# Two-layer encoder on one core: attention's small products in one place of each step, loads spread, local heads on all 128 rows

**Profile.** One profiled execution on the slowest core, in us unless ns is written; L12 is line 12 of the kernel. 1 busy time (PEld: TensorE's weight loads), 2 busy tenths in 40 slices (PEclk: granted clock), 3 DMA queues, 4 the chain that ended last, 5 costly groups with the idle time before them and its releaser, 6 DMA issues.

```text
span 2657.2 us, 32612 instructions
## 1 busy us (share of the span) xinstructions
PE 2489.5 (94%) x11608; PEld 1998.2 (75%) x11608; DVE 1418.5 (53%) x2845; ACT 830.3 (31%) x1711; POOL 1626.1 (61%) x2884
## 2 busy tenths in 40 slices
PE   8988898999999999899999999989999999998996
PEld 6766676877877778677777887767777777887885
DVE  4345635555655385145556375165655637466556
ACT  1124314444442121035453121044444411321221
POOL 6842365555655778666566677654555567786873
PEclk9988898999999999999999999989999999999998
DMA  6632223332322223433232323522332222333331
GB/s 193 190 84 76 79 77 102 84 96 76 95 72 69 90 72 118 115 84 104 86 90 73 95 80 103 137 82 83 88 88 76 72 72 80 109 106 99 99 95 64
DMA packets 347281, 249.17 MB, mean 94 GB/s; under 512 B 37291, under 2 KB 306927, under 8 KB 347119
## 3 DMA queue, kind: packets, MB, share of 16 engines
q1 hardware_dynamic: 321792, 211.01, 26.7%
q10 hardware_dynamic: 25327, 36.07, 5.2%
HBM read 226.32 MB, written 20.71 MB: 93 GB/s over the span
## 4 chain that ended last, share of the span: by engine, by line
PE 75%; DVE 14%; ACT 4%; DMA 3%; issue 2%; POOL 1%; ACTq 1%; SPq 0%; DVEq 0%
PE psum L769 45%; PE psum L996 13%; PE psum L864 6%; PE psum L819 3%; PE psum L797 3%; PE psum L850 2%; DVE conv L1402 2%; DVE room L1271 2%; DVE conv L1380 1%; ACT conv L1188 1%; DVE x_res L1551 1%; DMA w_raw<-in_w_in 1%; DVE hid L1407 1%; POOL w_lo L748 1%; DVE x_res L1586 1%
## 5 line engine op out<-in xcount | busy, mean ns | idle before, releaser
L745 POOL CAST w_hi<-w_raw 128x256 fp32r<-128x256 f32 x1440 | 562.2, 432 | 994.7 <-DMA w_raw<-in_w_up 527.0
L748 POOL TENSOR_TENSOR w_lo<-w_raw,w_hi 128x256 fp32r<-128x256 f32 x1440 | 1083.7, 783 | 0.0
L769 PE MATMUL psum<-x_hi,w_hi 128*128 128x512 f32 x2048 | 847.9, 414 | 40.2 <-POOL w_lo L748 19.8
L769 PE MATMUL psum<-x_hi,w_lo 128*128 128x512 f32 x2048 | 815.4, 398 | 0.0
L769 PE MATMUL psum<-x_lo,w_hi 128*128 128x512 f32 x2048 | 814.5, 398 | 0.0
L769 PEld LDWEIGHTS psum<-x_hi,w_hi 128*128 128x128 f32 x2048 | 394.9, 193 | 135.6 <-POOL w_lo L748 24.3
L996 PE MATMUL psum<-hid,w_hi 128*128 128x512 f32 x1408 | 452.2, 402 | 17.7 <-DVE x_res L1586 12.4
L769 PEld LDWEIGHTS psum<-x_hi,w_lo 128*128 128x128 f32 x2048 | 394.0, 192 | 87.7
L769 PEld LDWEIGHTS psum<-x_lo,w_hi 128*128 128x128 f32 x2048 | 395.0, 193 | 73.2 <-issue 1.7
L1380 DVE SCALAR_TENSOR_TENSOR conv<-psum,prm_all,conv 128x511 f32<-128x511 f32 x176 | 131.8, 749 | 463.5 <-ACT conv L1188 463.4
L996 PEld LDWEIGHTS psum<-hid,w_hi 128*128 128x128 f32 x1408 | 254.9, 190 | 76.3 <-DVE hid L1407 13.0
(11 more groups left out here) (126 smaller groups left out, 2265.8 us busy)
## 6 DMA issues: line engine op xcount, KB each, us to landing
w_raw<-in_w_up SPq DMA_DIRECT2D x176, 512.0 KB, 3.8
w_raw<-in_w_down SPq DMA_DIRECT2D x88, 512.0 KB, 3.7
w_raw<-in_w_in SPq DMA_DIRECT2D x36, 512.0 KB, 3.9
w_raw<-in_w_o SPq DMA_DIRECT2D x32, 512.0 KB, 4.1
qk_scratch<-stage_qk SPq DMA_DIRECT2D x48, 256.0 KB, 3.5
q_stack<-qk_scratch ACTq DMA_DIRECT2D x72, 128.0 KB, 2.7
k_stack<-qk_scratch ACTq DMA_DIRECT2D x36, 256.0 KB, 4.8
w_raw<-in_w_in SPq DMA_DIRECT2D x16, 384.0 KB, 3.5
```

Source lines behind the costliest of these rows:

```text
L745: nc.gpsimd.tensor_copy(w_hi[:, slot, cut], w_raw[:, slot, cut]).then_inc(s["w_high"], 1)
L748: i = nc.gpsimd.tensor_tensor(w_lo[:, slot, cut], w_raw[:, slot, cut], w_hi[:, slot, cut].bitcast(F32), ALU.subtract)
L769: mm = nc.tensor.matmul(o, w, v[:, k, :], start=(k == 0 and w is wh and v is x_hi[h]), stop=(k == KT - 1 and w is wl))
```

**Starting point.**

- time, median of 3 runs: 2650.52 us (2649.97 to 2664.36)
- profiled execution: 2659.14 us, span 2657.2 us
- busy: TensorE, VectorE, ScalarE, GpSimd: 2489.5, 1418.5, 830.3, 1626.1 us
- granted TensorE clock, mean: 0.971
- attention pass (0,0): 156.3 to 309.4 us
- attention pass (0,1): 417 to 822 us
- attention pass (1,0): 1143.3 to 1437.4 us
- attention pass (1,1): 1736.2 to 2117.3 us

**Reference program.**

```python
# local heads: 6 query heads of 64, 2 key/value heads; chunks of 64 see themselves and the chunk before
logits = einsum('bcqkgd,bcjkd->bckgqj', qc, kb) * HEAD_DIM ** -0.5 + bias
p = softmax(concatenate([where(valid, logits, NEG_INF), sink_logit], -1))[..., :-1]
oa = einsum('bckgqj,bcjkd->bcqkgd', p, vb)
# difference heads: 6 heads, two maps of 32 each, value width 64; chunks see all chunks up to their own
logits = einsum('bqhtd,bkhtd->bhtqk', qblk, k) * B_QK_DIM ** -0.5 + bias
p = softmax(where(mask, logits, NEG_INF))
ob = einsum('bhqk,bkhe->bqhe', p[:, :, 0] - lam * p[:, :, 1], v)
...
x = layer_norm(ALPHA * x + concatenate([oa, ob, oc], -1) @ w_o[l], ...)
x = layer_norm(ALPHA * x + conv_gated_mlp(x, w_up[l], conv_w[l], conv_b[l], w_down[l]), ...)
```

**Change tried.** Five things change.

1. `attend` puts three events of a step next to each other, in the order AV of unit u-4, AT of unit u-3, A1 of unit u, then AW of u-1 and, in half 1, A2 of u. Before, it was A1 of u, AW of u-1, AV of u-3, A2 of u, AT of u-2.
2. `share` gives A1, AT and AW nothing (but for the first A1), so no dense piece comes between the three; the dense pieces go ahead of AV, and ahead of A2.
3. The local heads' scores run over all 128 rows. `k_a` gets two copies, `k_a[:, a, :]`, in which the other key head's rows are zero (cleared once); the queries are taken with all rows, so the other head's queries meet zeros. A copy holds the half's 512 keys and the 128 ahead of them. `keys_of_a` fills it with two copies in half 1 and four in half 0, where there was one.
4. VectorE clears the unseen 64 columns of a local tile's logits, and the sums of all blocks run over 128 rows.
5. `load_head` takes a range of its six loads. ScalarE issues two of them after each of the first three local units that follow the head's global ones, and the near table after the third.

```diff
@@ attend
-    for u in range(UNITS + 3):
+    for u in range(UNITS + 4):
+        if u >= 4:
+            out.append(("AV", l, h, u - 4))
+        if 3 <= u < UNITS + 3:
+            out.append(("AT", l, h, u - 3))
         if u < UNITS:
             out.append(("A1", l, h, u))
         if 1 <= u <= UNITS:
             out.append(("AW", l, h, u - 1))
-        if u >= 3:
-            out.append(("AV", l, h, u - 3))
         if u < UNITS and h == 1 and unit_of(u)[0] == "b":
             out.append(("A2", l, h, u))
-        if 2 <= u < UNITS + 2:
-            out.append(("AT", l, h, u - 2))
@@ share
-    if kind in ("A1", "A2", "AW"):
-        wide = width_of(e[2], e[3])[1] / HALF
-        both = 2 if kind == "A1" and e[2] == 0 and unit_of(e[3])[0] == "b" else 1
-        return 0.4 + 0.6 * wide * both + 4.0 * (kind == "A1" and e[3] == 0)
+    if kind == "A1" and e[3] == 0:
+        return 5.0
+    if kind == "AV":
+
+        h, u = e[2], e[3] + 4
+        wide = width_of(h, min(u, UNITS - 1))[1] / HALF
+        return 1.6 + 1.2 * wide if u < UNITS and not (h == 1 and unit_of(u)[0] == "b") else 1.2 + 1.2 * wide
+    if kind == "A2":
+        return 0.8 + 1.2 * width_of(e[2], e[3])[1] / HALF
+    if kind in ("A1", "AT", "AW"):
+        return 0.0
...
-    return {"AV": 0.9, "AT": 0.8, "CW": 1.0, "V": 0.5, "MR": 2.0, "LM": 2.0, "LE": 2.0, "LF": 1.5}.get(kind, 1.0)
+    return {"CW": 1.0, "V": 0.5, "MR": 2.0, "LM": 2.0, "LE": 2.0, "LF": 1.5}.get(kind, 1.0)
@@ encoder
-        k_a = sb("k_a", S)[:, :]
+
+        k_a = sb("k_a", 2 * (HALF + P))[:, :].rearrange("p (a s) -> p a s", a=2)
...
+        def keys_of_a(e, copy):
+
+            for a in range(2):
+                rows = slice(HD * a, HD * (a + 1))
+                if e[2] == 0:
+                    copy(k_a[rows, a, 0:P], ring_bank(e)[rows, HALF - P:])
+                i = copy(k_a[rows, a, P:], ring_bank(e)[rows, :])
+            return i
@@ scores_of
-                    rows = slice(HD * (head // PAIRS), HD * (head // PAIRS) + HD)
-                    queries, keys = q_a[h][rows, head % PAIRS, :], k_a[rows, :]
+
+                    queries, keys = q_a[h][:, head % PAIRS, :], k_a[:, head // PAIRS, :]
+                first = lo * P if kind == "b" else (lo - h * HT + 1) * P
...
-                                          keys[:, lo * P + c:lo * P + to], start=True, stop=True)
+                                          keys[:, first + c:first + to], start=True, stop=True)
@@ sums
-                    seen = slice(unseen(h, u) if b == 0 else 0, P)
-                    mm = nc.tensor.matmul(ring_bank(e)[:, 0:HD], turned_w[h][seen, b * P:(b + 1) * P],
-                                          v_all[seen, lo + b, at:at + HD],
+                    mm = nc.tensor.matmul(ring_bank(e)[:, 0:HD], turned_w[h][:, b * P:(b + 1) * P],
+                                          v_all[:, lo + b, at:at + HD],
@@ scalar, attention
-                    load = last_of_head(e)
-                    if load and load[0] == "stacks":
-                        load_head(h, load[1])
-                        load_near(h, load[1])
-                    elif load:
-                        load_table(h, load[1])
+
+                    n = u % (2 * HT) - HT
+                    if n >= 0 and head_of_b(u) + 1 < B_HEADS and n < 3:
+                        load_head(h, head_of_b(u) + 1, range(2 * n, 2 * n + 2))
+                        if n == 2:
+                            load_near(h, head_of_b(u) + 1)
+                    elif n == HT - 1 and last_of_head(e):
+                        load_table(h, last_of_head(e)[1])
@@ vector
+                    if skip:
+                        nc.vector.memset(dst[:, 0:skip], 0.0)
...
+            for a in range(2):
+                nc.vector.memset(k_a[HD * (1 - a):HD * (2 - a), a, :], 0.0)
```

More of the change, by code:

```diff
@@ L69, in unit_of, with head_of_b @@
     return kind, head if kind == "b" else head // 2 + PAIRS * (head % 2), t
+def head_of_b(u):
+    return u // (2 * HT)
 def project(l, h):
@@ L1022, in constants, with load_head @@
                 act.dma_start(m_b, mask_b[:, :]).then_inc(s["small"], 16)
-            def load_head(h, head):
+            def load_head(h, head, parts=range(6)):
                 p, j = divmod(head, 2)
[L1027 to L1030, removed]
-                        act.dma_start(stack[QK * g:QK * (g + 1), :, 0:cut.stop - cut.start].bitcast(F32),
-                                      src.rearrange("(m r) c -> r m c", m=2)).then_inc(s["stacked"], 16)
+                for n in parts:
+                    v, g = divmod(n, 3)
+                    stack, cut = ((q_stack, slice(h * HALF, (h + 1) * HALF)), (k_stack, slice(0, (h + 1) * HALF)))[v]
+                    src = qk_dram[v, p, STACKED[v][g], 2 * j * QK:2 * (j + 1) * QK, cut]
+                    act.dma_start(stack[QK * g:QK * (g + 1), :, 0:cut.stop - cut.start].bitcast(F32),
+                                  src.rearrange("(m r) c -> r m c", m=2)).then_inc(s["stacked"], 16)
             def load_near(h, head):
@@ L1122, in _ @@
                         act.wait_ge(s[r + "_full"], after(e, r + "_full"))
-                        nc.scalar.copy(k_a[:, h * HALF:(h + 1) * HALF], ring_bank(e)).then_inc(s[r + "_free"], 1)
+                        i = keys_of_a(e, nc.scalar.copy)
+                        i.then_inc(s[r + "_free"], 1)
                 elif kind == "V":
@@ L1481, in _ @@
                         dve.wait_ge(s[full(e)], after(e, full(e)))
-                        nc.vector.tensor_copy(k_a[:, h * HALF:(h + 1) * HALF], ring_bank(e)).then_inc(s[free(e)], 1)
+                        i = keys_of_a(e, nc.vector.tensor_copy)
+                        i.then_inc(s[free(e)], 1)
                     elif what == "aq2" and l == 0:
```

**Outcome.** The edit saved 3.9% of the run time.

The changed kernel took 2555.86 us (2540.17 to 2561.2 in 4 runs), beside 2652.55 for the kernel before on the same chip: a ratio of 0.9613, 95% interval 0.9572 to 0.9653. In a second set it was 2547.77 beside 2661.50, 0.9571 (0.9530 to 0.9612). So 97 to 114 us went, where 83 had been forecast; 2568 us lies 12 above the first median and 20 above the second, and the range held both. The terms behind that number were less good than the number.

The account below looks back on a forecast made before the run. TensorE's own work was taken as the bound. 73 direct + 28 waits + 5 - 8 loads - 3 additions = 95, less 12 = 83 us, so 2576 us profiled, 2568 at the runs' median; range 2532 to 2614.

Parts of the forecast that it names:

- What bounds the kernel: Whole kernel: TensorE's own work, 75% of the chain, so a microsecond taken from it is worth nearly one.
- Rows: Local heads on 128 rows: sums 0.79 to 0.45 us, scores 0.73 to 0.33; 28.5 and 38 us saved.
- the conversion's 12: Taken off 95 us: half of the first pass's 18 us direct saving, and some 3 us for waits growing elsewhere.
- Small products together: Attention steps: putting sums directly before transposes saves 0.05 us a merge, 6 us in all.
- Order and waits: Attention passes: sums wait 20 us less for ScalarE's copy, scores 8 less for VectorE; 28 us, bounds 0 and 59.
- Loads spread: A head's seven DMA issues on ScalarE, spread over three steps: 8 us lost against some 5 won.
- Late loads: Rival at the first scores of 20 heads: loads land late; 5.5 us a head would give 2678 us; chance 0.03.
- Small additions: 84 clearings on VectorE, 6 to 10 us mostly hidden, and extra key copies: 3 us lost together, bounds 0 and 14.
- The clock in bursts: Rival: 48 bursts of small products in second-half passes slow TensorE's clock, costing 84 us: 2652 us; chance 0.04.
- The sum: Whole kernel: 73 + 28 + 5 - 8 - 3 = 95 us, less 12 makes 83 us saved.
- direct saving: TensorE's own work: 28.5 us from local sums, 38 from local scores, 7 from merges; 73 us.
- the forecast: Main case for the whole kernel: 2545 to 2600 us, likeliest 2568; chance 0.62.

Follow-up runs that it names:

- x2_rows_only: Kernel before with only the full-row local scores and sums, key copies with zeros and clearing; old order, shares and loads: 2603.63 us, ratio 0.9796.
- x7_old_shares: Changed kernel with the old shares, so dense pieces again come between sums, transposes and scores; new order kept: 2582.53 us, ratio 0.9726.
- x8_ramp: Changed kernel with a share of dense work for the scores of units 1 to 3, a pass's bare first steps: 2507.29 us, ratio 0.9430.
- x12_split: Changed kernel with each step's dense share cut in three, ahead of sums, transposes and scores; first steps stay bare: 2602.10 us, ratio 0.9789.
- x0_after_again: The changed kernel once more, unaltered, measured in a second set: 2547.77 us, ratio 0.9571 to the kernel before.
- x10_ramp_early: Changed kernel with dense shares for the first steps and each portion of a head's loads one step earlier: 2508.93 us, ratio 0.9456.

**Why the prediction was right, and where it wasn't.**

- *What bounds the kernel:* right. TensorE's own work is still 76% of the chain, and of the 60 us that the rows took from it alone, 52 came back at the end.
- *Rows:* the two prices, 0.45 and 0.33 us, came out as worked out; 46 to 57 of the 66 us reached the end. The 15 us of waits that took the place of some of it in x2_rows_only are what the conversion's 12 (half of the first pass's saving, and 3 us elsewhere) stood for. The Trainium skill's rule (TensorE: Matmul & The Clock Gate, "Part 3: Packing small matmuls — row/col tiling") that a load runs beside products only of another row group isn't borne out: two full-row scores cost 0.33 us in x2_rows_only, less than the two loads alone, 0.19 us each in that trace, one after the other. The dense stream shows the same: its products, all on 128 rows, start every 0.227 us, each with a load of 0.19.
- *Small products together:* 6 us was too little. A merge is worth 0.05, as read from the earlier trace rows, and some 0.02 more in the dense products behind (last section), 4 us for the 226 groups that went; but keeping the three kinds together is also what puts the dense work in the right place.
- *Order and waits:* the copy's part had the right size (22.5 us went, 20 forecast), the scores' part the wrong sign, so 14 went where 28 had been forecast; and the reason was wrong. "A whole step lies between a tile's transposes, ScalarE's copy of them and its sums" isn't enough: x7_old_shares has that order, and 20.8 us of waits. The step that failed is that I looked at the order of events and not at how much dense work stands in each gap; and part of the wait hung on the loads. The scores' 24.6 us did not shrink by 8 but grew to 33.1. One wait of 11.3 is VectorE's stall of the last section (before, one of 7.4 was). Another 14 us stand in the first 22 us of the three later passes, where the kernel before had 7 and x8_ramp has 0.4: the bare first steps, which the diff of `share` shows and which I did not follow. They can't be all of it: x2_rows_only and x7_old_shares, whose first steps have the old shares, wait 33.1 and 33.2 us too.
- *Loads spread:* wrong in sign. 8 us lost against 5 won had been forecast, and 32 to 35 were won. The step that failed is that I took the price of the issues from their share of the chain in the first pass (10.7 us), put down nothing won for the other passes, and never added the slow clock that follows each idle stretch. The page's ACTq share of 1% in the earlier trace rows is some 27 us over the span, and I had read past it. In pass (1,0) of the kernel before, the chain by line names the issues too (L1031), with 1.7% of 294 us.
- *Late loads:* the working (5 us of lead against 5.5 needed, 1.5 us for each of five heads) gave 8 us, the trace 2.4; one step less gave 36.5. So what is needed lies between one step and two.
- *Small additions:* the 84 clearings took 9.4 us of VectorE (112 ns each), within the 6 to 10, and the copies of the keys made TensorE wait 2.6 us in place of 1.0.

```profile
L1304 DVE MEMSET room<- 128x64 f32 x84 | 9.4, 112 | 25.2 <-PE psum L843 25.1
```

- *The clock in bursts:* right to give it little. Windows of the changed kernel over two of the longest bursts and the 3.5 us behind each:

```profile
419.80:422.10 2.30, 2.30 (x23) 2.26 (x22) 1.15 (x2) 2.04 (x3) 1.78 (x3) 1.00 0.44 130
422.10:425.60 3.50, 3.50 (x20) 2.98 (x19) 1.88 (x9) 3.46 (x7) 1.86 (x5) 1.00 0.44 133
666.50:668.90 2.40, 2.40 (x23) 2.36 (x21) 0.28 (x1) 0.11 (x1) 2.40 (x6) 1.00 0.00 0
668.90:672.40 3.50, 3.50 (x21) 2.98 (x20) 1.73 (x8) 2.38 (x6) 1.69 (x3) 1.00 0.49 117
```

The granted clock is 1.00 in all four, so these bursts did not lower it; where it fell in the stretches shown here, TensorE had waited before (the earlier trace rows and the last section).

- *The sum:* 83 forecast, 97 to 114 measured, and 119 between the two profiled executions, from which the sum started. There TensorE's busy time fell by 100.9 us and its idle time by 17.9 (167.7 to 149.8). Of the 100.9, the slow clock is 29.5 (59.4 before, 29.9 after); the 71 that are left stand beside the 73 of direct saving. Waits and clock together gave 47, where the sum, with the 12 of the conversion taken off, had 10 (28 + 5 - 8 - 3 - 12). So the direct saving held, and the step that failed is that no term stood for the slow clock behind a wait, in the loads above all. By parts: rows 66 less 12 (46 to 57 measured), merges, order and waits 35 (28 to 39), loads -3 (32 to 35), small additions -3. The parts alone come to 119 us (52 + 32 + 35), the whole to 97 to 114, so that what they share covered some of the loads' miss. That the time still lay in the forecast was in part luck: the second median stands 3 us above its lower end.

What stays open: how much the smaller amounts of dense work in the passes and the bare first steps cost each by itself, since x12_split and x7_old_shares differ in both; and why VectorE's stall of the last section lasts as long as it does. x8_ramp, 2507.29 us, beats both kernels.

**What to carry to other kernels.**

Price a small product by what it does to the stream around it, and look first at products that use half the rows: a product with zeros on all rows may cost half as much. When events are put together, ask of every gap how much dense work is left in it, at the first steps of a loop above all, where some events don't exist yet. DMA issues in a row on an engine that also feeds the busiest one are a wait like any other: spread them, count the slow clock behind the wait, and leave them as much lead as a landing needs.

**What was not expected of the hardware.**

The longest wait of the changed kernel, 11.3 us, isn't attention's at all. VectorE's product of two operands in SBUF (the gate, line L1430) takes 0.68 us when GpSimd is idle; this one took 9.01, and stood ahead of the scores' release. VectorE, GpSimd and TensorE of the changed kernel, each from its own timeline:

```profile
1096.62 9.01 DVE L1430 TENSOR_TENSOR conv<-conv 128x512 f32<-128x512 f32 x1
...
1094.07 2.79 POOL L771 TENSOR_TENSOR w_lo<-w_raw,w_hi 128x256 fp32r<-128x256 f32 x4
1096.82 1.43 POOL L768 CAST w_hi<-w_raw 128x256 fp32r<-128x256 f32 x4
...
1102.32 2.76 POOL L771 TENSOR_TENSOR w_lo<-w_raw,w_hi 128x256 fp32r<-128x256 f32 x4
...
1106.70 0.80 PE L843 MATMUL psum<-k_stack,q_stack 96*128 96x256 f32 x2 [11.33 <-DVE ust L1297]
```

GpSimd was splitting weights without a pause until 1105.08, and VectorE's product ended at 1105.63; the window from 1097.5 to 1114.6 then shows a granted clock of 0.50:

```profile
1097.50:1114.60 17.10, 6.37 (x15) 4.44 (x16) 15.13 (x28) 6.70 (x19) 7.58 (x15) 0.50 0.01 2
```

The kernel before has the same thing at another place, a product of 8.62 us just ahead of its last pass, and that is its longest wait for VectorE (7.4 us in the earlier trace rows). The Trainium skill, SBUF — State Buffer, "Who interferes with whom", says that a VectorE instruction with two SBUF inputs contends with a GpSimd instruction that reads SBUF. The trace agrees: of the 88 such products in the changed kernel, the 38 that started with GpSimd idle took 0.68 us each, and all longer ones started while a GpSimd instruction was running. Of those 50, 42 were done within 1.7 us, once that instruction or the one behind it had ended; the other 8 took 6.0 to 9.0 and ended 0.55 us after the last of a run of GpSimd instructions without a pause. Why these 8 were kept out so long, no run shows.

In x8_ramp the same product took 6.55 us, and the scores' wait there was 4.97 in place of 11.2 in x0_after_again; with 17.1 us at a granted clock of 0.50 behind it there (6.2 busy) and 3.4 in x8_ramp, that is the 8 us named above. x10_ramp_early has no such stall in that pass and took as long as x8_ramp, within the noise.

Behind every group of small products the first dense start comes 0.09 us late (422.09 to 422.45 above is 0.36, not 0.23), and the next three come 0.231 to 0.235 us apart in place of 0.227, some 0.02 us a group that the prediction's measure does not count.
